# Norm transitions by column and token halves, one-hots of six gate groups, keys picked in fp16

### Which function is being tuned?

```python
# first block; rms_norm(a, g) = a * rsqrt(mean(a*a, axis=-1) + EPS) * g
o = jnp.concatenate([o_nsa, o_dsa], axis=-1) @ w_out[l]
x = x + gt1[:, None] * rms_norm(o, g_post_mix[l])
h = rms_norm(x, g_pre_ffn[l]) * (1.0 + sc2[:, None]) + sh2[:, None]
y = jnp.square(jax.nn.relu(h @ w_up[l])) @ w_down[l]
x = x + gt2[:, None] * rms_norm(y, g_post_ffn[l])
...
# second block, PEER layer; 128 x 128 experts, 8 heads, the best 16 each
q = (x_blk @ w_query).reshape(b, t, PEER_HEADS, 2, HALF_KEY)
scores = jnp.einsum('bthcd,hcnd->bthcn', q, sub_keys).astype(jnp.float32)
top_s, top_i = lax.top_k(scores, PEER_TOPK)
cand_s = top_s[..., 0, :, None] + top_s[..., 1, None, :]
cand_i = top_i[..., 0, :, None] * N_KEYS + top_i[..., 1, None, :]
best_s, pos = lax.top_k(cand_s.reshape(b, t, PEER_HEADS, PEER_TOPK * PEER_TOPK), PEER_TOPK)
expert_idx = jnp.take_along_axis(cand_i.reshape(b, t, PEER_HEADS, -1), pos, axis=-1)
gate = jax.nn.softmax(best_s, axis=-1)
u, v = expert_u[expert_idx], expert_v[expert_idx]
act = jax.nn.gelu(jnp.einsum('btd,bthkd->bthk', x_blk, u).astype(jnp.float32), approximate=False)
return jnp.einsum('bthk,bthkd->btd', (gate * act).astype(v.dtype), v)
```

### What was edited?

The rows of a norm are announced by token halves: squares, root, reciprocal and scaling go one half of 128 tokens after the other, and the transposes wait for one half at a time. After `out` and `down` ScalarE squares the results in PSUM, column half by column half, instead of copying them to SBUF first; VectorE multiplies by the gain from PSUM as they come, and one instruction scales and adds to `x` where two stood. The broadcast of the gains (`gg`) moves between the two column halves of `out`. The product for the memory's keys and values (`mkv`) is cut by token half: one stays ahead of h2T, the other goes ahead of h3T, and its two weight tiles are loaded twice. In PEER, the two one-hot comparisons of a group become one instruction of 128x1024; four more buffers for them lie in the space of the last u tiles' scores and serve the groups until that space is needed; VectorE makes a group's one-hots as soon as its buffer is free. The key numbers reach VectorE one pair earlier (`IDS_AT`), the exponential two pairs earlier, and keys are picked with fp16 operands.

```diff
+    tiles += [("mem_kv", 1, k) for k in range(2)]
...
-EXP_AT, IDS_AT, GATES_AT = 28, 31, 33
+EXP_AT, IDS_AT, GATES_AT = 26, 30, 33
 
 
 GATE_SLOT = [4 * GATES_AT + e * 4 * (PAIRS - GATES_AT) // GROUPS for e in range(GROUPS)]
 GATE_TURN = {slot: e for e, slot in enumerate(GATE_SLOT)}
+
+
+AHEAD = 4
+HOT_SIZE = 2 * 2 * N_KEYS + 2 * 2 * N_KEYS
+AHEAD_AT = N_KEYS * T // 2 - AHEAD * HOT_SIZE
+AHEAD_GROUPS = sum(slot < 4 * (HALF_PAIRS + AHEAD_AT // (2 * T)) for slot in GATE_SLOT)
+HOT_BUFFER = [e % (AHEAD + 2) if e < AHEAD_GROUPS else e % 2 for e in range(GROUPS)]
+HOT_BEFORE = [max([f for f in range(e) if HOT_BUFFER[f] == HOT_BUFFER[e]], default=-1) for e in range(GROUPS)]
 
...
+        if n == 0:
+            for m in range(4):
+                rotate(("gg", m), every)
+    rotate(("mkv", 0), every)
     transposed("h2T")
     for n in range(16):
         rotate(("up", n), [0, 1, 2, 3])
...
+    rotate(("mkv", 1), every)
...
-        hot1 = sb("hot1", [2, P, 4], F16)
-        hot2 = sb("hot2", [2, P, 4], F16)
+        hots = sb("hots", [2, 2, P, 4], F16)
...
-        idx1f = take(TB, 16, TOPK)
+        idx1f = take(TB, 16 * TOPK // 2).bitcast(F16)
...
-        idx2f = take(2 * TB, SLOTS)
-        pick = take(2048)
+        idx2f = take(2 * TB, SLOTS // 2).bitcast(F16)
+        pick = take(1024).bitcast(F16)
...
+        ahead = [area[0][:, AHEAD_AT + n * HOT_SIZE:AHEAD_AT + (n + 1) * HOT_SIZE].bitcast(F16) for n in range(AHEAD)]
+
+        def hot_keys(e):
+
+            b = HOT_BUFFER[e]
+            v = hots[:, b] if b < 2 else ahead[b - 2][:, 0:8 * P].rearrange("p (r n t) -> p r n t", r=2, t=4)
+            return v
+
+        def hot_gated(e):
+
+            b = HOT_BUFFER[e]
+            v = hotg[:, b] if b < 2 else ahead[b - 2][:, 8 * P:16 * P].rearrange(
+                "p (r a n i) -> p r a n i", r=2, a=2, i=2)
+            return v
 
...
-            def rows_to_features(what, src):
-
-                for q in range(4):
-                    ps = begin((what, q))
-                    for kk in range(2):
-                        for tb in range(TB):
-                            k = 2 * q + kk
-                            last = nc.tensor.transpose(ps[:, kk * T + tb * P:kk * T + (tb + 1) * P],
-                                                       src[:, tb, k * P:(k + 1) * P], ident[:, :])
-                    end(last, (what, q))
+            def rows_to_features(what, src, norm=None):
+
+                out_ = [begin((what, q)) for q in range(4)]
+                for tb in range(TB):
+                    if norm is not None:
+                        pe.wait_ge(s_xn, 2 * norm + tb + 1)
+                    for k in range(KD):
+                        q, kk = k // 2, k % 2
+                        last = nc.tensor.transpose(out_[q][:, kk * T + tb * P:kk * T + (tb + 1) * P],
+                                                   src[:, tb, k * P:(k + 1) * P], ident[:, :])
+                        if tb == 1 and kk == 1:
+                            end(last, (what, q))
...
+            def memory_rows(tb):
+
+                ps = begin(("mkv", tb))
+                for half in range(2):
+                    arrived(("mem_kv", tb, half))
                     for kk in range(4):
                         k = 4 * half + kk
-                        last = mm(out_[tb][:, :], memT[:, k, tokens(tb)], km(("mem_kv", 0, half))[:, kk, :],
+                        last = mm(ps[:, :], memT[:, k, tokens(tb)], km(("mem_kv", tb, half))[:, kk, :],
                                   start=(k == 0), stop=(k == KD - 1))
-                    if half == 1:
-                        end(last, ("mkv", tb))
-            pe.drain().then_inc(w_used, 2)
-            pe.wait_ge(s_xn, 3)
-            rows_to_features("h2T", tmp)
+                end(last, ("mkv", tb))
+                pe.drain().then_inc(w_used, 2)
+
+            wait_hT("memT")
+            memory_rows(0)
+            rows_to_features("h2T", tmp, 2)
             for n in range(8):
                 project_features("up", n, [("up", 2 * n), ("up", 2 * n + 1)])
             out_ = {}
...
-            pe.wait_ge(s_xn, 4)
-            rows_to_features("h3T", tmp)
+            memory_rows(1)
+            rows_to_features("h3T", tmp, 3)
...
-                        last = mm(ps[:, i * P:(i + 1) * P], hot1[:, e % 2, :, i], hotg[:, e % 2, part, i // 2, :, i % 2],
+                        last = mm(ps[:, i * P:(i + 1) * P], hot_keys(e)[:, 0, :, i],
+                                  hot_gated(e)[:, part, i // 2, :, i % 2],
...
-                if n == IDS_AT - 2:
+                if n == IDS_AT - 1:
...
+            def row_root(j, tb, bias):
+
+                nc.scalar.activation(rms[:, 2 * j + tb:2 * j + tb + 1], ssq[:, 2 * j + tb:2 * j + tb + 1], ACT.Sqrt,
+                                     bias=bias, scale=1.0 / D).then_inc(s_ssq, 1)
+
+            def root(j, src, stage=None):
 
                 for tb in range(TB):
+                    if stage is not None:
+                        act.wait_ge(s_x1, 2 * stage + tb + 1)
                     link(nc.scalar.activation(junk, src[:, tb, :], ACT.Square,
-                                              accum_out=ssq[:, 2 * i + tb:2 * i + tb + 1]))
-                nc.scalar.activation(rms[:, 2 * i:2 * i + 2], ssq[:, 2 * i:2 * i + 2], ACT.Sqrt,
-                                     bias=eps, scale=1.0 / D).then_inc(s_ssq, 1)
+                                              accum_out=ssq[:, 2 * j + tb:2 * j + tb + 1]))
+                    row_root(j, tb, eps)
+
+            def row_squares(what, j):
+
+                for tb in range(TB):
+                    ps = wait_full(act, (what, 0, tb))
+                    ins = nc.scalar.activation(junk[:, tb * 512:(tb + 1) * 512], ps[:, :], ACT.Square,
+                                               accum_out=halfsq[:, tb:tb + 1])
+                    ins.then_inc(s_psq, 1)
+                act.wait_ge(s_psq, 4 * (j // 2) - 2)
+                link(nc.scalar.activation(halfms, halfsq[:, 0:2], ACT.Identity, bias=eps, scale=1.0 / D))
+                for tb in range(TB):
+                    ps = wait_full(act, (what, 1, tb))
+                    ins = nc.scalar.activation(junk[:, 0:512], ps[:, :], ACT.Square,
+                                               accum_out=ssq[:, 2 * j + tb:2 * j + tb + 1])
+                    ins.then_inc(s_psq, 1)
+                    act.wait_ge(s_psq, 4 * (j // 2) - 1 + tb)
+                    row_root(j, tb, halfms[:, tb:tb + 1])
...
-            def rows_out(what, i):
-
-                for n in range(2):
-                    for tb in range(TB):
-                        ps = wait_full(act, (what, n, tb))
-                        ins = nc.scalar.copy(tmp[:, tb, n * 512:(n + 1) * 512], ps[:, :])
-                        free(ins, (what, n, tb))
-                for n in range(2):
-                    for tb in range(TB):
-                        wait_read(act, (what, n, tb))
-                root(i, tmp)
-
-            rows_out("out", 2)
             for n in range(4):
                 ps = wait_full(act, ("gg", n))
                 free(nc.scalar.copy(ggb[:, n // 2, (n % 2) * 512:(n % 2 + 1) * 512], ps[:, :]), ("gg", n))
+            row_squares("out", 2)
             high_parts(("up", 0, 0))
-            act.wait_ge(s_x1, 1)
-            root(3, x)
+            root(3, x, 0)
             features_high("h2T", gain2, mod[:, 24:32])
             for n in range(16):
                 if n % 2 == 0:
...
+            def row_recip(i, tb):
+
+                j = 2 * (i % 6) + tb
+                dve.wait_ge(s_ssq, 2 * i + tb + 1)
+                link(nc.vector.reciprocal(rstd[:, j:j + 1], rms[:, j:j + 1]))
+                return rstd[:, j:j + 1]
+
             def normed(i, src, dst=tmp):
 
-                j = i % 6
-                dve.wait_ge(s_ssq, i + 1)
-                link(nc.vector.reciprocal(rstd[:, 2 * j:2 * j + 2], rms[:, 2 * j:2 * j + 2]))
                 for tb in range(TB):
-                    ins = ts(dst[:, tb, :], src[:, tb, :], rstd[:, 2 * j + tb:2 * j + tb + 1], None, ALU.mult)
-                    if tb == 0:
-                        link(ins)
-                ins.then_inc(s_xn, 1)
+                    r = row_recip(i, tb)
+                    ts(dst[:, tb, :], src[:, tb, :], r, None, ALU.mult).then_inc(s_xn, 1)
...
-            def residual(i, ggrow):
-
-                dve.wait_ge(s_ssq, i + 1)
-                j = i % 6
-                link(nc.vector.reciprocal(rstd[:, 2 * j:2 * j + 2], rms[:, 2 * j:2 * j + 2]))
+            def gained(what, i, n, tb, ggrow):
+
+                ps = wait_full(dve, (what, n, tb))
+                dve.wait_ge(s_psq, 4 * (i // 2 - 1) + 2 * n + tb + 1)
+                cols = slice(n * 512, (n + 1) * 512)
+                free(tt(tmp[:, tb, cols], ps[:, :], ggrow[:, cols], ALU.mult), (what, n, tb))
+
+            def residual(what, i, ggrow):
+
                 for tb in range(TB):
```

(126 more changed lines are left out.)

9 lines of the change are left out of this document (3 added, 6 removed).

### What did one profiled run look like?

How to read it: one execution, slowest core, us unless ns; L and a number is a source line. 1 busy time by engine, 2 the same in 40 slices (tenths; PEclk the granted TensorE clock), 3 DMA queues, 4 the chain that set the end, 5 groups by cost and what they waited for, 6 DMA issues and landing times.

```text
span 1574.4 us, 22797 instructions
## 1 busy us (share of the span) xinstructions
PE 1443.9 (92%) x8952; PEld 1253.7 (80%) x8952; DVE 884.4 (56%) x1571; ACT 745.4 (47%) x1356; POOL 908.5 (58%) x665
## 2 busy tenths in 40 slices
PE   5898998999998599979999989998998999999998
PEld 2685667689886598658999889988998888888886
DVE  4645884356411677543489955999997334322222
ACT  2442212455544466434444445444544555555554
POOL 0540001466765454135679998776776777767775
PEclk9895555999999799989999999999999999999999
DMA  9342342344555132114544545544555666555552
GB/s 387 124 161 107 107 161 107 114 182 163 184 187 187 61 128 108 54 58 149 195 163 163 184 161 182 180 168 168 175 180 204 229 244 249 219 187 189 195 195 90
DMA packets 48298, 261.65 MB, mean 166 GB/s; under 512 B 5440, under 2 KB 14016, under 8 KB 19008
## 3 DMA queue, kind: packets, MB, share of 16 engines
q1 hardware_dynamic: 37984, 249.58, 44.0%
q10 hardware_dynamic: 10208, 10.63, 1.9%
HBM read 250.75 MB, written 9.44 MB: 165 GB/s over the span
## 4 chain that ended last, share of the span: by engine, by line
PE 60%; DVE 24%; PEld 6%; POOL 3%; ACT 3%; issue 2%; DMA 1%; PEldq 1%; DVEq 0%; SPq 0%; ACTq 0%
PE bank L1297 22%; PE bank L699 18%; PE bank L731 17%; PEld bank L731 6%; DVE hotg L2454 5%; DVE hot L2451 4%; DVE hot L2450 4%; POOL v_lo L1782 3%; PE bank L1076 1%; DVE arena L2466 1%; DVE arena L1897 1%; DMA ring<-w_dram 1%; ACT arena L1353 1%; DVE ada L1897 1%; DVE arena L2334 1%
## 5 line engine op out<-in xcount | busy, mean ns | idle before, releaser
L1782 POOL TENSOR_TENSOR v_lo<-ring,v_hi 128x512 fp32r<-128x512 f32 x448 | 614.5, 1386 | 186.3 <-ACT v_hi L1712 176.7
L1774 POOL TENSOR_TENSOR v_lo<-ring,d_hi 128x512 fp32r<-128x512 f32 x213 | 293.7, 1388 | 468.8 <-ACT d_hi L1395 398.8
L1712 ACT CAST v_hi<-ring 128x512 fp32r<-128x512 f32 x512 | 317.3, 621 | 372.4 <-PE bank L699 211.2
L699 PE MATMUL bank<-hT_hi,v_hi 128*128 128x256 f32 x1024 | 294.7, 288 | 9.5 <-POOL v_lo L1782 9.5
L699 PE MATMUL bank<-hT_lo,v_hi 128*128 128x256 f32 x1024 | 289.6, 283 | 0.0
L699 PE MATMUL bank<-hT_hi,v_lo 128*128 128x256 f32 x1024 | 288.1, 281 | 0.0
L1395 ACT CAST d_hi<-ring 128x512 fp32r<-128x512 f32 x236 | 144.0, 620 | 184.9 <-PE bank L731 143.9
L1297 PE MATMUL bank<-v_hi,mix_hi 128*128 128x512 f32 x512 | 202.1, 395 | 3.2 <-DVE mix_lo L2481 3.2
L699 PEld LDWEIGHTS bank<-hT_hi,v_hi 128*128 128x128 f32 x1024 | 194.8, 190 | 11.1 <-POOL v_lo L1782 6.1
L1297 PE MATMUL bank<-v_hi,mix_lo 128*128 128x512 f32 x512 | 200.7, 392 | 0.0
L1297 PE MATMUL bank<-v_lo,mix_hi 128*128 128x512 f32 x512 | 199.2, 389 | 0.0
(11 more groups left out here) (316 smaller groups left out, 2413.0 us busy)
## 6 DMA issues: line engine op xcount, KB each, us to landing
ring<-w_dram SPq DMA_DIRECT2D x228, 1024.0 KB, 4.8
gate_dram<-gput ACTq DMA_DIRECT2D x64, 128.0 KB, 2.4
gget<-gate_dram SPq DMA_DIRECT2D x32, 256.0 KB, 4.9
x<-x_dram SPq DMA_DIRECT2D x1, 1024.0 KB, 5.6
arena<-mem_dram ACTq DMA_DIRECT2D x1, 1024.0 KB, 12.6
out_dram<-x SPq DMA_DIRECT2D x1, 1024.0 KB, 4.0
arena<-const_dram ACTq DMA_DIRECT2D x1, 884.0 KB, 8.7
arena<-vec_dram ACTq DMA_DIRECT2D x1, 144.0 KB, 4.6
```

The source lines that it names most:

```text
L699: return nc.tensor.matmul(out_, lhsT, rhs, start=start, stop=stop)
L1712: nc.scalar.copy(v_hi[:, r, :], quarter(at, r)).then_inc(s_vhi, 1)
L1774: nc.gpsimd.tensor_tensor(v_lo[:, r, :], dense_quarter(d, r), d_hi[:, r, :], ALU.subtract).then_inc(s_dpl, 1)
L1782: nc.gpsimd.tensor_tensor(v_lo[:, r, :], quarter(at, r), v_hi[:, r, :], ALU.subtract).then_inc(s_plo, 1)
```

### What were the times without the change?

| what | value |
|---|---|
| time, median of 3 runs | 1572.77 us (1571.89 to 1572.81) |
| profiled execution: its own time / its span | 1576.24 us / 1574.4 us |
| granted clock of TensorE, mean | 0.928 |
| busy: PE, PEld | 1443.9 us (92%), 1253.7 us (80%) |
| busy: DVE, ACT, POOL | 884.4 us (56%), 745.4 us (47%), 908.5 us (58%) |
| 967 to 1215 us: DVE `hot` L2450 / L2451, 128x512 fp16, 64 each | 997 / 1102 ns mean |
| 967 to 1215 us: DVE `hotg` L2454, 128x512 fp16, 128 | 763 ns mean |
| 967 to 1215 us: POOL `v_lo` L1782, 128x512, 133 | 182.6 us busy, 1382 ns mean |
| around 510 us: ACT square of a 128x1024 half, its accumulator read, the root | 1.06, 0.19, 0.29 us |
| around 510 us: DVE 128x1024 `stt` or add, alone / beside GpSimd | 1.28 / 2.17 us |
| 299 to 313 us: PE 32 matmuls of `mkv` | 13.90 us |

### Did it help?

Faster: a run takes 1.1% less time than it did.

The changed kernel takes 1554.12 us (median; 1554.04 to 1559.91) beside 1572.79 us for the kernel before in the same comparison: 18.7 us less, a ratio of 0.989 with a 95% interval of 0.9867 to 0.9914. The profiled execution was the slowest of the four, 1559.91 us with a span of 1558.1 us at a mean granted clock of 0.929. Both kernels were traced once more later (the spans were 1565.4 and 1554.0 us).

A forecast was written before the change was run, and what follows sets the result against it. It took TensorE, 92% busy, to bound the kernel nearly everywhere, so only its standstills could yield: 8 + 4 + 2 + 10 = 24 us, giving 1549 us, 8 times in 10 between 1538 and 1560.

The forecast's parts named there:

- After `down`, 8 us less by halves and one pass fewer.: Gap between dense matmuls after `down`: 15 us for 23, so 8 us less, with 7 us of `mkv` fitting inside.
- After `out`, 4 us less.: Gap after `out`: shorter norm chain and 7 of 13.9 us of `mkv` leave, but TensorE is busy otherwise; 4 us.
- 2 us for the gap after `out2` and the start.: Gap after the second block's output product, together with the kernel's start: 2 us less.
- 10 us in the gates, from waits of 17.7 us less 5 us at the start.: Gate stage: TensorE's 17.7 us of one-hot waits go, some 5 us of new waiting comes; 10 us taken off.
- the prediction's own 987 less 980.63: Gate stage: first `first_gated`, at 980.63 before, comes near 987 after six groups; counted as some 5 us of new waiting.
- The way to the slower side: Merged comparison as long as two, late `first_gated` holding TensorE 15 us, transitions' gain lost; near 1577 us, slower chance 0.03.

The follow-up runs named there:

- the PEER part alone: Kernel before plus merged one-hot comparisons, up to six groups ahead, ids one pair earlier and keys picked in fp16; 1567.38 us beside 1572.39, ratio 0.9974.
- the transitions alone: Changed kernel with PEER put back as before, keeping the norms by halves, moved gg and split mkv; 1570.14 us beside 1572.39, repeated at 1570.52 beside 1572.25.
- the padded kernel: Kernel before with the SBUF tensor stat at 176 floats for 160, the new ones unread; 1582.74 us beside 1572.77, ratio 1.0066.
- the slower start: Changed kernel with the one-hot lead growing one group in every four, two groups instead of six before first_gated(0); 1558.42 us beside 1572.39, ratio 0.9904.

### Why was the prediction right in direction, and 5 us too far?

The change is faster because TensorE stands still less. Four stretches got shorter by 27 us: after `out` 5.9, `up` to the end of `down`'s transition 9.6, the scores during which VectorE picks keys 4.7, the gates 6.9. That is the main cause of the measured 18.7 us. In two traces of each kernel 13 of the 27 came back in other stretches: at the opening of the second block 4.1, from its scores to the experts' 4.4, in the value stage 3.9, at the start 0.9. The prediction of 1549 us came within 5 us of the 1554.1 measured, and in part by luck: one of its terms (2 us) failed, one (10 us) was 3 too large, two were some 2 us too small, and a gain of 4.7 us and those losses of 13 had no term at all.

- **After `down`, 8 us less by halves and one pass fewer.** Right: from the last dense matmul to the next it is 14.3 us instead of 23.0, and the 7.1 us of `mkv`, the product for the memory's keys and values, fit inside. One part of it came back at once. The second half of `mkv`, its head norm and the copies to fp16 (`iota4` alone 1.51 us) now stand on VectorE's chain before the queries' norm of the second block, some 3 us of work; the copy of `iota4` had taken 0.42 us inside `up`. The stretch that they open is 4.1 us longer (127.5 in both traces, 124.0 and 122.9 before); in five other traces with the same transitions it was 125.1 to 127.0, so 2 to 4 us belong to the change. The prediction counted the moved product as TensorE's alone.
- **After `out`, 4 us less.** Right, and more came: 5.9.
- **2 us for the gap after `out2` and the start.** It failed. Between the last matmul of `out2`, the second block's output product, and the first of `wq`, the experts' query product, it is 9.2 us where it was 9.5. The eight matmuls that seed the accumulators wait for both halves of `x`, stand ahead of the transposes on TensorE and take 3.7 us, before as after; behind them the transposes had waited only 0.77 us for the norm, and that was all that halves could win. Part of it went again behind the transposes (a wait of 2.29 us for 1.64). The start won nothing either: 266.6 and 268.3 us to the first transposes of the attention output, 267.5 and 265.7 before.
- **10 us in the gates, from waits of 17.7 us less 5 us at the start.** The size is near (6.9 us from two traces of each; 8 by the first two), and the new wait at the start is there, 3.8 us. (By the prediction's own 987 less 980.63 it would have been 6.) The reasons were half right: the earlier start and the merged comparison go with the gain, the four more buffers do not. With two buffers instead of six the kernel took 1551.8 us, no more than the change, and the gate stage 245.4 us against 246.7. VectorE was busy for 229 of the 244 us of this stage, which fits that no lead built up. The Trainium skill, SBUF — State Buffer, section on the two separate sides of SBUF, has the port pair that VectorE and GpSimd share as an exclusive lock for the whole instruction. The trace agrees: one comparison of 128x1024 takes 0.69 us where it begins while GpSimd stands, and 1.78 us behind one of GpSimd's subtractions, and so two instructions merged save one such wait.
- **Picking in fp16 had no term.** It should have had one: the scores that run meanwhile are 4.7 us shorter, in each of two traces, and TensorE, which waited 9.5 us there for GpSimd's low parts in both traces, now waits 4.2 and 5.3. With the PEER part alone the stretch was as short (185.4 us for 190.4), so it is that part's; the picking was not tried by itself. The multiplication of 128x2048 takes 2.19 us where it took 3.25; the comparison hardly gained (3.07 for 3.03 to 3.28).
- **The way to the slower side** was a merged comparison as long as the two, and contention between VectorE and GpSimd that eats the transitions' gain. It did not come. The merged comparison does not take as long as the two (1.38 us mean against 1.00 and 1.10 together).
- **What the sum lacked was a loss in the value stage.** The sum took that stage as fixed, as its code is. It took 355.3 and 357.8 us where it had taken 351.9 and 353.4, at 434 matmuls in 100 us for 439. That pace is worth 3.4 us; the spread within each pair is the low clock of the stage's first matmuls, which comes and goes between executions of one kernel. The cause of the pace is shown: the new tensors push `v_lo`, `mix_hi`, `mix_lo` and the arena up by 96 bytes in SBUF. With the whole change and the operands at their old places the stage was back at 351.9 us and 439 matmuls, and the kernel took 1550.8 us. The kernel before with 64 unused bytes in the same spot took 1582.7 us beside 1572.8, at 430 matmuls in 100 us.

That last point also explains much of a riddle: the kernel with the transitions alone took 1570.1 us, with the PEER part alone 1567.4, as if they brought 2 and 5 us. The transitions alone shift the operands by 64 bytes, the worst place measured; the value stage took 361.3 and 361.5 us, 8.7 more than before on average (6.8 by the pace, the rest by the clock of its first matmuls), and hides most of the 13 us that they win up to the second block's hgrn scores. The PEER part alone shifts them by 32 bytes: it wins 11 us and gives 5.6 back in the value stage, which leaves the measured 5. So most of the riddle is settled; what is left for the transitions, 2 to 3 us, stays open; in one of their two traces a low clock at the hgrn scores took 6 us by itself. From the hgrn scores (one of the second block's mixers) to the expert scores the changed kernel lost 4.4 us on average, but not always: the same 82 matmuls took 20.5 us in one trace and 15.8 in another of the same kernel, at mean granted clocks of 0.63 and 0.89 over 20 us, more of them at 1.2 GHz in the first. No run here ties that to the change.

### What carries over to other kernels?

Before a gap is priced, list what else is queued on each engine inside it: the norm's chain after `out2` got shorter, but it had ended only 0.77 us behind the seeds, and work moved into one gap lengthened the next. An instruction of VectorE that comes behind one of GpSimd's can cost the wait more than its own length (1.78 us for 0.69 here), so merging two is worth a look; four more buffers for an engine that was busy 94% of the time brought nothing. Transposes ordered by halves fill their banks late by the code, and the wait behind them grew by 0.7 to 1.2 us at each transition. When parts of a change don't add up, count the matmuls per 100 us, at a full granted clock, in a stage that nobody changed, and keep new small tensors behind the large ones, so that the operands of the long stages keep their places.

### What did the runs show of the hardware that was not expected?

TensorE's pace in the value stage, with fp32 operands of 512 columns at a full granted clock and no waits, depends on where operands lie within a partition of SBUF. With them at the old place, and 32, 64 and 96 bytes higher, it made 439, 432, 430 and 434 matmuls in 100 us; 439 was seen in two traces of before and in the change with the old places, 430 or 431 in two of the transitions alone and in the padded kernel, 434 or 435 in all four kernels or repeats with the change's own places (the change twice, with two buffers, with the slower start). `v_hi` did not move; `v_lo`, `mix_hi`, `mix_lo` and the arena did, with all that the other engines read and write there. Which of them matters was not tried.

The kept traces say something on the nature of it. From one matmul's start to the next it is 232, 226 and 228 ns by turns with the old places, in three traces on more than one chip, and 235, 228 and 237 in the padded kernel; nine in ten of these distances lie within 1 ns of the pattern from the first round to the last. The mean is 228.9 ns in all three traces with the old places, 233.3 in all three with 64 bytes, 231.1 in all four with 96, 232.2 in the one with 32. The pattern repeats every three matmuls with the old places, while ScalarE casts and GpSimd or VectorE subtracts once in six, and the kernel before made 439 and 438 matmuls in two stretches of 100 us in which the DMA moved 222 and 191 GB/s. That speaks for a fixed property of each operand's place and against a meeting with other engines' accesses, without proving it. The stage of `down` (360 matmuls of the same shape) took 84.56 to 84.58 us in all of them and does not feel it. The Trainium skill, SBUF — State Buffer, section on the two separate sides of SBUF, says that within the engine side only the shared port pair causes contention, and that TensorE never waits on anyone. The traces agree as far as they go: no wait of TensorE shows in them, and the distances are too regular for one. Yet the pace differs by 2%, and why the place sets it stays open.

And a comparison of a kernel with itself gave a ratio of 1.0015 with an interval of 1.0005 to 1.0025: here a difference of about 0.15% says nothing, however narrow its interval.
